# A two-layer hybrid decoder trunk on eight cores: retention filled in another order, a ninth row of X, and three transposing DMAs behind the output projection

### What is the reference?

```python
for l in range(DEPTH):                               # 2; x is (8, 2048, 1024) float32
    h = rmsnorm(x, norm_mix_pre[l])
    q, k, v, g_ret, sc_b, sc_c, sc_x, cf_a, cf_b, gates = jnp.split(h @ w_in[l], split_idx, axis=-1)
    # retention, 4 heads, chunks of 128 tokens
    o = head_groupnorm(retention_chunkwise(rotary(q), rotary(k) * 64 ** -0.5, v))
    y_ret = (silu(g_ret) * o) @ w_ret_out[l]
    y_sc = (sc_b * causal_dwconv(sc_c * sc_x, sc_conv_w[l])) @ w_sc_out[l]
    c = causal_dwconv(cf_a * sigmoid(cf_b), cf_conv_w[l], cf_conv_b[l])          # 31 taps
    y_cf = silu(layernorm(c, cf_ln_g[l], cf_ln_b[l])) @ w_cf_out[l]
    merged = sum over branches of sigmoid(gates) * y
    x = x + rmsnorm(merged @ w_o[l], norm_mix_post[l])
    h = rmsnorm(x, norm_ffn_pre[l])
    gate, val = jnp.split(causal_dwconv(h @ w_up[l], ffn_conv_w[l]), 2, axis=-1)  # 3 taps
    x = x + rmsnorm((silu(gate) * val) @ w_down[l], norm_ffn_post[l])

# retention_chunkwise, per head, chunk n:
#   o_n = ((q_n k_n^T) * decay) v_n + (q_n R_n) * xi ;  R_{n+1} = gamma^128 R_n + (k_n * zeta)^T v_n
```

### Which lines change?

- Retention is refilled: BEFORE_O and BEHIND_O say what projections stand before and behind a step's outputs. The convolution projection c(0, 0) and c(1, 0) now stand ahead of retention, around q and k, and v and g of tokens 0 and 1 behind them. In stage 0 the g projections of these stand behind the outputs of step 0.
- The second product of the rotary embedding moves from GpSimd to VectorE. The scaled copy of q (QXT) is gone: the decay mask is reshaped so that each row of the output is scaled alike, and the eps of the head norm is scaled to match. The state RS keeps only the halves that are used.
- X has nine rows. Tile t + 1 of the second half is loaded into the row that tile t has left, one row ahead. Tile 7 of "m" is turned by DMA as well.
- The squares write to a scratch tile (SQ), no longer to HN.
- Behind the output projection tiles 0 to 2 are turned by DMA, and up's second blocks are cut into a part of 384 columns and one of 128 for j = 0.
- The order of the first loads is changed.

The diff, cut to its core:

```diff
 P_BANKS = (2, 3, 4, 5)
 
-FILL = {0: (("q", 1, 0),), 1: (("k", 1, 0),), 2: (("c", 0, 0), ("c", 0, 1)), 3: (("c", 1, 0), ("c", 1, 1)),
-        4: (("c", 2, 0), ("c", 2, 1)), 5: (("c", 3, 0), ("c", 3, 1)), 6: (("v", 0, 0), ("v", 1, 0)), 7: (("v", 2, 0), ("v", 3, 0))}
+BEFORE_O = {0: (("c", 0, 1),), 1: (("q", 1, 0),), 2: (("k", 1, 0),), 3: (("c", 2, 1),),
+            4: (("c", 3, 0),), 5: (("v", 0, 0),), 6: (("v", 1, 0),), 7: (("v", 3, 0),)}
+BEHIND_O = {0: (("c", 1, 1),), 1: (), 2: (("c", 2, 0),), 3: (), 4: (("c", 3, 1),), 5: (), 6: (("v", 2, 0),), 7: ()}
+
+BEFORE_O_0 = {0: (("q", 1, 0),), 1: (("k", 1, 0),), 2: (("c", 2, 0),), 3: (("c", 3, 0),),
+              4: (("c", 3, 1),), 5: (("v", 0, 0),), 6: (("v", 1, 0),), 7: (("v", 3, 0),)}
+BEHIND_O_0 = {0: (("g", 0, 0), ("g", 1, 0)), 1: (), 2: (("c", 2, 1),), 3: (), 4: (), 5: (), 6: (("v", 2, 0),), 7: ()}
+
+
+def before_o(s, i):
+    return (BEFORE_O_0 if s == 0 else BEFORE_O)[i]
+
+
+def behind_o(s, i):
+    return (BEHIND_O_0 if s == 0 else BEHIND_O)[i]
+
...
     for h in range(4):
-        dm = np.where(c >= m, gam[h] ** np.maximum(c - m, 0), 0.0) * 0.125
+        dm = np.where(c >= m, gam[h] ** (-m - 1.0), 0.0) * 0.125
         sl_ = [0, 2, 1, 3][h]
         cst[:, C_DM + sl_ * 128:C_DM + (sl_ + 1) * 128] = dm
         cst[:, C_ZS + h] = 0.125 * gam[h] ** (127 - np.arange(128))
+        cst[:, C_EP + h] = EPS * gam[h] ** (-2.0 * (np.arange(128) + 1.0))
     p = np.arange(128)
     for ch in range(2):
         hh = ch * 2 + p // 64
-        xi = gam[hh][:, None] ** (np.arange(128)[None, :] + 1.0)
-        cst[:, C_XI + ch * 128:C_XI + (ch + 1) * 128] = xi
...
-    X = nc.alloc_sbuf_tensor("X", [128, 8, D], F32)
+    X = nc.alloc_sbuf_tensor("X", [128, 9, D], F32)
...
-    LAST = {"v": 5, "g": 6, "cf0": 1, "cf1": 2, "cf2": 3, "cf3": 4}
+    LAST = {"cf0": 0, "cf1": 1, "qk": 2, "cf2": 3, "cf3": 4, "v": 5, "g": 6}
...
-    def before(s, i):
-
-        return (s, i - 1) if i > 0 else (s - 2, 7)
+    def row(s, t):
+
+        return t if s < 2 else (t - 1) % 9
 
...
-            return t < 7 and sub == "m" and s > 0
+            return s > 0 if sub == "m" else t < 3
...
             def first(s):
                 banks.p = 0
                 if s == 0:
+                    banks.order = ()
                     for t in range(4):
-                        transposes(s, "m", t, turn=True)
+                        transposes(s, "m", t)
+                    cf_proj(s, 0, 0)
                     qk(s, "q", 0)
-                    transposes(s, "m", 4, turn=True)
+                    transposes(s, "m", 4)
+                    transposes(s, "m", 5)
                     qk(s, "k", 0)
-                    transposes(s, "m", 5, turn=True)
+                    transposes(s, "m", 6)
+                    transposes(s, "m", 7)
+                    cf_proj(s, 0, 1)
+                    cf_proj(s, 1, 0)
+                    cf_proj(s, 1, 1)
+                    vg(s, 0, "v")
+                    vg(s, 1, "v")
+                else:
+                    banks.order = (2, 3, 4, 5, 0, 1, 2, 3, 0, 1, 4, 5)
+                    cf_proj(s, 0, 0)
+                    qk(s, "q", 0)
+                    cf_proj(s, 1, 0)
+                    qk(s, "k", 0)
                     vg(s, 0)
-                    transposes(s, "m", 6, turn=True)
-                else:
-                    vg(s, 0)
-                    qk(s, "q", 0)
-                    qk(s, "k", 0)
-                vg(s, 1)
-                transposes(s, "m", 7, turn=True)
+                    vg(s, 1)
                 kts(s, 0)
 
...
             def ret(s):
@@ -574,13 +599,14 @@
                     if 1 <= i <= 6:
                         vg(s, i + 1)
                         kts(s, i + 1)
-                    fill(s, *FILL[i][0])
+                    for f in before_o(s, i):
+                        fill(s, *f)
                     if i == 0:
                         kts(s, 1)
                     outputs(s, i)
                     if i > 0:
                         gated(s, i - 1)
-                    for f in FILL[i][1:]:
+                    for f in behind_o(s, i):
                         fill(s, *f)
                 for b in (S_A, S_B):
...
                     y.then_inc(y_mm.h, y_mm.inc(k))
-                    if t >= LAG:
+                    if t >= 3 + LAG:
                         transposes(s, "f", t - LAG)
                 for h in range(2):
                     y_mm.note(("block", block_no[(s, "wo%d" % h)]))
 
             def up(s):
-                def take(j):
-                    at = []
-                    for gv in range(2):
-                        b, free = banks.take(("up", s, j, gv), up_dve, (s, j, gv), 2)
-                        freed(free)
-                        at.append(b)
-                    return at
-
-                def half(at, j, gv, pt):
+                def take(j, gv):
+                    b, free = banks.take(("up", s, j, gv), up_dve, (s, j, gv), 2)
+                    freed(free)
+                    return b
+
+                def part(b, j, gv, lo, hi):
                     W = ring(s, "up%d" % j)
                     for kc in range(8):
-                        u = pe.e.matmul(PS[:, at[gv] + pt, :], lhsT=W[:, kc, gv * 128:(gv + 1) * 128],
-                                        rhs=HT[:, kc, pt * 512:(pt + 1) * 512], start=kc == 0, stop=kc == 7)
-                    if pt == 1:
+                        u = pe.e.matmul(PS[:, b + lo // 512, lo % 512:lo % 512 + hi - lo], lhsT=W[:, kc, gv * 128:(gv + 1) * 128],
+                                        rhs=HT[:, kc, lo:hi], start=kc == 0, stop=kc == 7)
+                    if hi == 1024:
                         u.then_inc(up_mm.h, up_mm.inc((s, j, gv)))
                         if gv == 1:
                             up_mm.note(("block", block_no[(s, "up%d" % j)]))
 
-                at = [take(0), take(1)]
-                spare = [at[1][0] + 1, at[1][1] + 1, at[1][0] + 1]
-                late = list(range(8 - LAG, 8))
-                ht_ready(s, "f", 3)
+                for t in range(4):
+                    ht_ready(s, "f", t)
                 block_ready(s, "up0")
-                half(at[0], 0, 0, 0)
-                half(at[0], 0, 1, 0)
-                transposes(s, "f", late[0], spare[0])
+                b00, b01 = take(0, 0), take(0, 1)
+                part(b00, 0, 0, 0, 512)
+                b10 = take(1, 0)
+                transposes(s, "f", 5, b10 + 1)
+                part(b01, 0, 1, 0, 512)
+                b11 = take(1, 1)
                 block_ready(s, "up1")
-                half(at[1], 1, 0, 0)
-                transposes(s, "f", late[1], spare[1])
-                half(at[1], 1, 1, 0)
-                ht_ready(s, "f", late[0])
-                transposes(s, "f", late[2], spare[2])
+                part(b10, 1, 0, 0, 512)
+                transposes(s, "f", 6, b11 + 1)
+                part(b11, 1, 1, 0, 512)
+                ht_ready(s, "f", 5)
+                transposes(s, "f", 7, b10 + 1)
+                ht_ready(s, "f", 6)
+                part(b00, 0, 0, 512, 896)
+                part(b01, 0, 1, 512, 896)
                 ht_ready(s, "f", 7)
-                for j in range(2):
-                    for gv in range(2):
-                        half(at[j], j, gv, 1)
+                part(b00, 0, 0, 896, 1024)
+                part(b01, 0, 1, 896, 1024)
+                part(b10, 1, 0, 512, 1024)
+                part(b11, 1, 1, 512, 1024)
                 for j in range(2, NFF):
                     block_ready(s, "up%d" % j)
-                    at = take(j)
                     for gv in range(2):
-                        for pt in range(2):
-                            half(at, j, gv, pt)
+                        b = take(j, gv)
+                        part(b, j, gv, 0, 512)
+                        part(b, j, gv, 512, 1024)
 
...
                 act.wait_ge(y_mm, k)
-                act.wait_ge(post_act, (k[0], k[1], t - 2))
-                act.e.activation(out=SQ[k[1]][t % 2], in_=pair(("y",) + k), func=AF.Square, scale=1.0 / 32.0,
+                act.wait_ge(post_act, (k[0], k[1], t - 1))
+                act.e.activation(out=SQ[k[1]][JUNK_Y], in_=pair(("y",) + k), func=AF.Square, scale=1.0 / 32.0,
...
-                if by_dma(s, sub, t - 2):
-                    act.wait_ge(ht_in[t % 2], (s, sub, t - 2))
-                else:
-                    act.wait_ge(pre_mm, (s, sub, t - 2))
-                act.e.activation(out=HN[sub][t % 2], in_=X[:, t, :], func=AF.Square, scale=1.0 / 32.0,
+                act.wait_ge(pre_act, (s, sub, t - 1, "ss"))
+                act.e.activation(out=SQ[sub][JUNK_X], in_=X[:, row(s, t), :], func=AF.Square, scale=1.0 / 32.0,
...
                 dve.wait_ge(pre_pool, k)
                 dve.wait_ge(gpre_in, (s, sub))
-                dve.e.scalar_tensor_tensor(out=HN[sub][t % 2], in0=X[:, t, :], scalar=NRM[:, 3, t:t + 1], in1=GPRE[:],
```

(202 more changed lines are left out.)

130 lines of the change are left out of this document (56 added, 74 removed).

### What did one profiled run look like?

The page is one execution under the profiler, slowest core; times in us unless marked ns, Lnnn a source line. Parts: engine busy times, 40 slices in busy tenths (PEclk is TensorE's granted clock), DMA queues, the critical chain, the costliest instruction groups (busy, mean ns, idle before and its releaser), DMA issues.

```text
span 2289.7 us, 32096 instructions; the slowest of 8 cores (2285.4 to 2289.7 us)
## 1 busy us (share of the span) xinstructions
PE 2154.0 (94%) x11184; PEld 992.5 (43%) x11184; DVE 1297.0 (57%) x1885; ACT 831.1 (36%) x1300; POOL 525.5 (23%) x661
## 2 busy tenths in 40 slices
PE   3899998999899999999959999999998999989997
PEld 1444444444344444444424444444443444444443
DVE  4645457774554446676355454667636544467752
ACT  3343235442135224443113522444422442254420
POOL 2110024442210003443121000344312100044320
PEclk9999999999899999999979999999999999999999
DMA  8373458842246345854434634585412553468301
GB/s 189 80 128 63 77 83 134 127 70 45 51 94 116 63 81 93 156 92 91 109 90 93 118 63 81 93 151 98 74 28 60 112 98 65 79 105 144 65 19 56
DMA packets 75518, 208.11 MB, mean 91 GB/s; under 512 B 28896, under 2 KB 29024, under 8 KB 68704
## 3 DMA queue, kind: packets, MB, share of 16 engines
q0 software_dynamic: 31104, 148.91, 38.4%
q1 hardware_dynamic: 44256, 57.14, 9.9%
HBM read 336.77 MB, written 12.65 MB: 153 GB/s over the span
## 4 chain that ended last, share of the span: by engine, by line
PE 86%; DVE 6%; issue 3%; DMA 2%; ACT 1%; POOL 1%; SPq 0%; DVEq 0%; ACTq 0%; POOLq 0%
PE PS L701 26%; PE PS L654 14%; PE PS L747 10%; PE PS L602 7%; PE PS L666 7%; PE PS L448 5%; PE PS L681 5%; PE PS L484 4%; PE PS L463 2%; PE PS L431 2%; DMA X<-x 1%; DVE arena L1045 1%; PE PS L614 1%; PE PS L416 1%; DMA GPRE<-gbc 1%
## 5 line engine op out<-in xcount | busy, mean ns | idle before, releaser
L701 PE MATMUL PS<-HT,RING 128*128 128x512 bf16 x2816 | 619.4, 383 | 24.5 <-ACT HT L794 17.1
L701 PEld LDWEIGHTS PS<-HT,RING 128*128 128x128 bf16 x2816 | 276.4, 99 | 361.3 <-issue 38.7
L654 PE MATMUL PS<-HT,RING 128*128 128x512 bf16 x1536 | 362.9, 379 | 0.0
L943 ACT ACTIVATE arena<-PS,PVt 128x1024 f32<-128x1024 f32 x176 | 196.0, 1115 | 302.2 <-PE PS L701 302.2
L747 PE MATMUL PS<-arena 128*128 128x512 bf16 x1400 | 303.5, 379 | 0.0
L1299 DVE SCALAR_TENSOR_TENSOR arena<-PS,PVt,arena 128x1023 f32<-128x1023 f32 x176 | 225.7, 1283 | 123.5 <-ACT FH L945 71.7
L1453 POOL TENSOR_TENSOR arena<-arena 128x1024 bf16<-128x1024 f32 x88 | 206.9, 2352 | 364.8 <-DVE arena L1307 185.8
L1263 DVE SCALAR_TENSOR_TENSOR arena<-arena,PS 128x512 f32<-128x512 f32 x192 | 131.9, 687 | 266.0 <-PE PS L666 258.4
L921 ACT ACTIVATE arena<-PS 128x512 f32<-128x512 f32 x192 | 114.6, 597 | 395.2 <-PE PS L654 391.7
L1357 POOL DMA_DIRECT2D RING<-wst x172 | 97.4, 570 | 686.9 <-PE PS L666 490.5
L1302 DVE SCALAR_TENSOR_TENSOR arena<-PS,PVt,arena 128x1022 f32<-128x1022 f32 x176 | 225.4, 1281 | 18.4
(11 more groups left out here) (102 smaller groups left out, 2022.7 us busy)
## 6 DMA issues: line engine op xcount, KB each, us to landing
RING<-wst POOLq DMA_DIRECT2D x104, 512.0 KB, 7.5
RING<-wst POOLq DMA_DIRECT2D x32, 1152.0 KB, 10.2
arena<-wst POOLq DMA_DIRECT2D x44, 512.0 KB, 7.5
RING<-wst POOLq DMA_DIRECT2D x20, 1024.0 KB, 9.2
arena<-glu SPq DMA_DIRECT2D x64, 263.0 KB, 5.5
RING<-wst POOLq DMA_DIRECT2D x16, 768.0 KB, 15.9
X<-x SPq DMA_DIRECT2D x16, 512.0 KB, 5.7
out<-arena SPq DMA_DIRECT2D x16, 512.0 KB, 2.8
```

The lines of the kernel that those rows point to most:

```text
L654: t = pe.e.matmul(PS[:, b, :], lhsT=Wg[:, kc, br * 128:(br + 1) * 128], rhs=HT[:, kc, sl], start=kc == 0, stop=kc == 7)
L701: u = pe.e.matmul(PS[:, at[gv] + pt, :], lhsT=W[:, kc, gv * 128:(gv + 1) * 128], rhs=HT[:, kc, pt * 512:(pt + 1) * 512], start=kc == 0, st ...
L943: a = act.e.activation(out=ACC[j % 2][gv], in_=pair(("up",) + key), func=AF.Copy, scale=PV[:, l, c:c + 1])
```

### How fast was the old version?

| | |
|---|---|
| median of 3 runs | 2291.57 us (2291.14 to 2292.22) |
| the profiled execution: span of its slowest core | 2289.7 us |
| spans of the 8 cores | 2285.4 to 2289.7 us |
| mean granted TensorE clock of the cores | 0.980 to 0.982 |
| TensorE (PE) busy | 2154.0 us, 94% |
| VectorE (DVE) busy | 1297.0 us, 57% |
| ScalarE (ACT) busy | 831.1 us, 36% |
| GpSimd (POOL) busy | 525.5 us, 23% |

### What happened to the run time?

The kernel needs nearly the same time, 0.49% more.

The changed kernel is no faster: its time is 1.0049 times that of before, with a 95% interval of 1.0031 to 1.0068. The forecast was 2222 us, between 2203 and 2253 us.

The account below looks back on a forecast made before the run. PE (TensorE) was taken to bound the kernel. Gains of 55.7 + 14 + 7 + 8 + 6.6 = 91 us, against 21 us of losses, gave 2222 us, between 2203 and 2253 us.

Parts of the forecast that it names:

- The waits at the start of stages go, 55.7 us, and with them some 14 us of slowed clock: Stage starts: PE's waits for rotary embedding, state product and ScalarE nearly all go, 55.7 us; 14 us of clock return.
- The first transposes come 7 us earlier: Kernel start: the 24.7 us before the first transposes shrink by some 7, as GPRE lands behind fewer loads.
- The wait for HT behind the output projection halves, 8 us: Behind wo, the output projection: PE's wait for HT, 17.1 us in all, halves, giving 8 us.
- Tiles turned by DMA take 6.6 us off TensorE: Fifteen tiles turned by DMA instead of PE, at 0.44 us each, take 6.6 us off PE's work.
- 21 us are taken back, for VectorE's rate, narrow parts and new waits in retention's first steps: Loss of 21 us: VectorE slower than wo per tile behind it, narrow parts, new waits in retention's first steps.
- The way to the other side: Behind wo: transposing DMAs over 10 us each stall VectorE, wo and up; with new retention waits about 2305 us; slower, 0.04.

### Why was the prediction wrong: two new waits took back the gain it had rightly found?

The measured outcome, 0.5% slower where 3% faster was forecast, has two main causes, and each was undone alone, and both together.

- **Transposing DMAs among weight loads, about 40 us.** In the change three tiles behind each output projection are turned by DMA while GpSimd loads six 512 KB blocks of w_down. The DMAs then land 5.2 to 21.1 us after issue on the slowest core. VectorE, which works in order, waits for the buffer that the DMA reads before it can write the next normalised tile, and TensorE stops at the transposes of that tile, 7.7 us in stage 0 and 15.0 us in stage 1: the projection takes 37 to 46 us in place of 30. With these tiles turned by TensorE the kernel took 2262.7 us in place of 2300.2 and 2306.1 us; with the DMAs kept and the loads moved into up it took 2262.5 us, and the DMAs landed in 2.7 to 2.8 us.
- **Diagonals written too late, 52 us.** Before each block of the convolution, VectorE writes the matrices with its filter taps on their diagonals. The new order of the fill puts the third block right behind the outputs of retention's step 6 and the fourth ahead of those of step 7. In the old order another block lay between, as cover for VectorE, which writes the diagonals behind statistics and state, and the waits came to 3.2 us in all. Now eight waits came to 40 us, and the matmuls behind them took 5.3 us, at a lower granted clock, in place of 3.6 us. With VectorE's diagonals at the head of their step, and the tiles turned by TensorE, the kernel took 2210.5 us in place of 2262.7 us.

With both undone the change is 81.8 us faster than before (2210.5 against 2292.3 us in the same comparison), where 70 us were forecast. That the two are near each other is in part luck: up gained 26.5 us where 8 were forecast, while stage 0's start and retention lost 4.5 us where 7 us and its share of the waits were to be gained, and the short convolution lost 5.0 us that weren't forecast. Point by point:

- *The waits at the start of stages go, 55.7 us, and with them some 14 us of slowed clock.* Right for stages 1 to 3, and well sized. With both causes undone retention took 98.1, 98.0 and 97.4 us there, in place of 112.1, 133.0 and 111.0: 62.6 us less. What of it comes from the new order, the rotary product's move to VectorE or the ninth row of X, no run separates. The granted clock in the window at stage 1's start was 1.00 in place of 0.85.
- *The first transposes come 7 us earlier.* They came 9 us earlier (24.7 to 15.7 us), but nothing came of it. VectorE then waited 22 us for zeros to land in HBM, since the first gated product of the convolution now stands ahead of the next tiles, and start and retention of stage 0 took 154.8 in place of 150.3 us. The prediction never followed stage 0 beyond its first wait. With the product moved behind those tiles it took 150.3 us; the wait for tile 4 of x, which the change loads later, then stood next.
- *The wait for HT behind the output projection halves, 8 us.* Mis-sized. Up became 25.1 us shorter over four stages on the slowest core of the change and 26.5 us with both causes undone, where TensorE turned these tiles; so this gain doesn't come from the DMAs. That it comes from up's new parts and order, and how much of it from the squares that no longer wait for a tile's buffer, no run shows.
- *Tiles turned by DMA take 6.6 us off TensorE.* They did, and for the twelve tiles behind the output projection the time was not gained: projection and up of stage 0 together took 184.9 us with undisturbed DMAs and 185.0 us without. The prediction had allowed for such a return.
- *21 us are taken back, for VectorE's rate, narrow parts and new waits in retention's first steps.* This is the step that failed: two costs alone took back some 90 us, 38 to 43 us behind the output projection and 52 us in retention. It looked for new waits at the beginning of retention, where TensorE waited before, and not at its end, where the diagonals had had just enough cover. For the transposing DMAs it counted TensorE's time and VectorE's rate, but nothing for a late landing; and the rate cost nothing, since with the loads elsewhere TensorE was never idle in stage 0's projection.
- *The way to the other side: transposing DMAs of over 10 us each behind the output projection, and about 2305 us.* This is what happened on the slowest core, where the longest landing behind each of the four projections was 13.8 to 21.1 us; the new waits in retention that it adds came too, but in its last steps. The forecast gave a slower kernel a chance of 0.04. It took the DMA engines behind the output projection for two thirds busy; the trace of before has them 0.81 to 0.88 busy in the four projections. And it knew a landing of 3.1 us, from places where they had little to do, and charged nothing more in its sum. The Trainium skill, on its page "DMA: Bandwidth & Descriptors", section "Issuing engines are not separate DMA queues", says that DMAs issued by the scalar, sync or gpsimd engine run on the same 16 DMA engines and interleave. The runs agree: beside GpSimd's loads SyncE's transposes landed in 5.2 to 21.1 us, and without them in 2.7 to 2.8 us.

The rival explanation of the first cause, VectorE's 3.85 us of work a tile against 3.45 us of matmuls, was ruled out: with the same work on VectorE, the projection of stage 0 took 29.9 us with TensorE's transposes and 28.7 us with the DMAs kept and the loads moved into up. Why one core's DMAs were hit more than another's (projections of stage 2 at 43.3 us on core 4 and 29.0 us on core 0 of one execution) stays open; no run separated what the cores share from the order of the packets of one core.

### What carries over to other kernels?

- Price a DMA by its landing time under the load of the place it moves to. One that holds a buffer which an in-order engine must write next puts its worst landing, not its median, on the path of everything that this engine feeds.
- When work that fills TensorE's gaps is moved from the end of a phase to its start, list what each moved piece was covering for, and move the producers with it. Here two vector instructions at the head of their step were worth 52 us.
- Where cores with the same work drift apart (33.7 us here, 4.3 us before), look for a shared or loaded transfer on the path.

### What did the runs show of the hardware?

- A transposing DMA of a 128x1024 bf16 tile landed in 2.7 us with a DMA share of 0.33 in stage 0's output projection, and in 6.7 to 14.1 us with 0.91 at the same place; the longest took 21.1 us, in stage 1.
- The DMA of 62 KB of zeros into rows of 31 elements took 19.7 us to land among the first loads; before, issued behind more loads, 35.0 us.
- After a TensorE wait of 4.88 us the next 64 narrow convolution matmuls took 5.32 us, at a granted clock of 0.68, and 3.64 us at 1.00 without the wait. Such a wait thus cost 6.6 us.
